# A Trainium2 kernel for a hybrid diffusion layer: fewer products for the token count, an earlier gather, and the turned picks and weights behind the first expert tiles

## Chip, cores and metric

The kernel runs on one core of one Trainium2 chip. The metric is the device time of one execution in microseconds (us). TensorE is called PE, VectorE DVE, ScalarE ACT, GpSimd POOL and SyncE SP, as in the profile.

## The reference, cut to what matters

One inference step of a network with one layer: adaptive norms, three mixers (a state space scan, attention, pooling), a merge, and a mixture of experts. 128 context tokens and 256 latent tokens pass through the same weights. The change lies in the router's end and the start of the experts:

```
scores = sigmoid(h @ w_router)                      # 384 tokens x 16 experts
biased = scores + b_router
group_score = sum(top_k(biased.reshape(4 groups, 4 experts), 2))
best = argmax(group_score)                          # one group of four experts for each token
idx = top_k(biased within the best group, 2)
gate = one_hot(idx) * (scores[idx] / sum(scores[idx]))
act = silu(h @ w_gate[e]) * (h @ w_up[e]) * gate[e] # D 2048, D_FF 512
out = sum over e of act @ w_down[e]
```

## The kernel before, in words

All matrices are fp32. A product with a weight tile is made of three single-pass products: weight and operand are each split into a high part (a copy rounded by ACT, `whi`) and a low part (the difference, by DVE, `wlo`), and high x high, high x low and low x high are added in PSUM. Weights come as tiles of 128x1024 (512 KB). They are loaded by SP into a ring of R = 6 buffers `raw`, and split into a ring of W = 3 pairs `whi`, `wlo`, LEAD = 2 tiles ahead of PE. A tile's buffer is loaded again when its low part is done; a pair is split again when PE has used it (`N.used`).

`out_phase` is the output projection. At its end the residual is scaled, turned to token-major by products with the identity, and the router's logits come out beside it. DVE then makes scores, ranks, the chosen experts and `gb` (`group_best`), which is 1 for each token's best group (L1835). PE counts tokens: for each of three token chunks of 128 and each of the four groups, `B[7]` receives the number of tokens of that group up to this one (a product with a triangle of ones for the own chunk, and with all ones for the chunks before, L1896), and the total per group (L1898). That is six and three fp32 products, each of which the trace shows as two instructions. DVE works on the gate weights meanwhile (L1837 to L1844) and then turns the counts into `N.slot`, the place of each token in its group, or -1 (L1846 to L1850).

`expert_rounds` is a block of its own: all engines meet at the border. Round r serves up to 128 tokens of each group; rounds 1 and 2 run only when a group has more than 128 or 256 tokens. A round begins with a head, and then handles the four groups one after the other (`group(i, half)`). The head does this:

- DVE subtracts 128 r from the slots (`E.sr`, L2036) and makes twelve picks (L2039): for group g and chunk c a 128x128 matrix that is 1 where a token has a slot. It goes group by group. POOL zeroes the picks of two groups beyond the fourth, since the gather always reads two groups at once.
- PE waits for all twelve, transposes them (L2227) into banks 0 to 3, and ACT copies them to `place` (L2000), which is used for the first time when the outputs of the first group are scattered back. Then PE multiplies the picks with the gate weights (L2231, twelve products with 16 columns, 24 instructions), and DVE copies four columns per group to `E.gws` (L2043), used for the first time by the activation of the first expert.
- PE gathers the tokens of the first group (`pick_block`, L2149 and L2150): sixteen blocks of six products with 256 columns, two blocks to a bank. ACT and DVE split each bank to `group_hi` and `group_lo` (L1971, L2047).

Then come 96 weight tiles per group. `t` is the number of the tile in the group. Lines written into the tile loop of each engine's `group` say what else is done in front of or behind which tile. A product with a tile is six matmuls with 512 columns (L2171 to L2173). The tiles 0 to 7 are the first expert's gate, 8 to 15 its up projection; the first down projection starts at tile 24.

Of the kernel before, what the change touches and what calls it, by code (L numbers as in the profile page):

```python
# [7 lines left out]
F32 = mybir.dt.float32  # L8
# [1588 lines left out]
class Experts:  # L1597


    def __init__(self, N):  # L1600
# [53 lines left out]
        self.den = sb("weight_sum", [P, NCH], F32)  # L1654
        self.cm = sb("most_f", [P, 1], F32)
        assert N.at <= kept_top
        N.at, N.top = after, kept_top
# [8 lines left out]
def out_phase(N, E):  # L1666
# [10 lines left out]
    s_mm, s_h, s_hh, s_hl, s_lg = [sem("out_" + n) for n in ("turned", "h", "h_hi", "h_lo", "logit_parts")]  # L1677
    s_lt, s_ex, s_gb, s_cu = [sem("out_" + n) for n in ("logits", "exp", "best", "cumsum")]
    units = [(q, c) for q in range(KB // 2) for c in range(NCH)]
# [9 lines left out]
    with nc.Block() as block:  # L1689
# [20 lines left out]
        @block.gpsimd  # L1710
        def _(pool):
            nc.gpsimd.memset(E.shift[:, :, :, P:P + NE], 0.0).then_inc(s_zero, 1)

        @block.scalar
        def _(act):
# [10 lines left out]
            for i in range(iters):  # L1726
                for t, (kind, _o) in enumerate(OUT_ORDER):
                    if kind == "own":
                        N.act_hi(act, i, body, t)
                    if t == ada_end + 1:  # L1730
                        ada_row(N, act, i)
                    if i == 0 and t == 1:
                        act.wait_ge(s_bt, 1)
                        A(E.rows[:, :], B[5][0:32, 0:P], ACT.Copy).then_inc(s_rows, 1)
                        act.wait_ge(s_mod, 1)
                    if i == 0 and t == 3:
                        A(E.turn[:, :, 0:P], N.ident[:, :].unsqueeze(1).to_broadcast([P, KB, P]), ACT.Copy).then_inc(s_turn, 1)
                    if i == 1 and t == 9:
                        act.wait_ge(s_cs, 1)
                        act.wait_ge(s_zero, 1)  # L1740
                        A(E.shift[:, :, 0, P:P + NE], two(B[5][:, 0:2 * NE]), ACT.Copy).then_inc(s_cl, 1)
                    if t - 1 in own_end:
                        of_block(4 * i + own_end.index(t - 1))
                    if t == 0 and i:
                        of_block(4 * i - 1)
# [11 lines left out]
        def _(dve):  # L1757
# [52 lines left out]
            for n, (q, c) in enumerate(units):  # L1810
# [6 lines left out]
                if n >= 2:  # L1817
# [17 lines left out]
            V.tensor_scalar(gb[:, :, :], gr[:, :, :], 0.5, None, ALU.is_lt).then_inc(s_gb, 1)  # L1835
            dve.wait_ge(s_gb, 1)
            st.chain(V.tensor_tensor(sel[:, :, :], sel[:, :, :],  # L1837
                                     gb[:, :, :].rearrange("p c g -> p (c g)").unsqueeze(2).to_broadcast([P, 12, 4]), ALU.mult))
# [14 lines left out]
        def _(pe):  # L1853
# [39 lines left out]
            pe.wait_ge(N.ada_sems[0], N.ada0 + iters - N.by_dve)  # L1893
            for c in range(NCH):
                for b in range(c + 1):
                    mm(B[7][:, c * NG:(c + 1) * NG], (E.tri if b == c else N.ones)[:, :], E.gb[:, b, :], start=(b == 0), stop=(b == c))  # L1896
            for b in range(NCH):
                last = mm(B[7][:, 16:16 + NG], N.ones[:, :], E.gb[:, b, :], start=(b == 0), stop=(b == NCH - 1))  # L1898
            last.then_inc(s_cu, 1)
# [17 lines left out]
def expert_rounds(N, E):  # L1917
# [18 lines left out]
    with nc.Block() as block:  # L1936
# [25 lines left out]
        def _(act):  # L1962
            most = []

            def run(r):
# [13 lines left out]
                def group(i, half):  # L1979
                    for t in range(GL):  # L1980
                        if i * body + half * GL + t + LEAD < 2 * body:
                            N.act_hi(act, i, body, half * GL + t)
                        if t < 4 and i + half:
                            out_high(i, half * GL - 1, t)
                        for j in range(4):
                            if t == GATE_END[j] + 2:
# [8 lines left out]
                        for p, (bank, _tiles, at) in enumerate(PICKS):  # L1995
                            if t == at and i * 2 + half < NG - 1:
                                group_high(picked(g0, i, half), p, bank, E.xhi[1 - half])
                for g in range(NG):
                    act.wait_ge(E.s_ptr, NG * r + g + 1)
                    A(E.place[:, g + 1, :], B[g][:, 0:T], ACT.Copy).then_inc(E.s_pl, 1)  # L2000
                if r:
# [20 lines left out]
        def _(dve):  # L2022
            most = []

            def run(r):
# [8 lines left out]
                st = Steps(dve, E.st_sem)  # L2034
                st.n = STEPS * r
                st.chain(V.tensor_scalar(E.sr[:, :, :], N.slot[:, :, :], float(-P * r), None, ALU.add))  # L2036
                for g in range(NG):
                    for c in range(NCH):
                        V.tensor_scalar(E.pick[:, c, g, :], N.iota[:, :], E.sr[:, c, g:g + 1], None, ALU.is_equal)\  # L2039
                            .then_inc(E.s_pick, 1)  # L2040
                dve.wait_ge(E.s_w, r + 1)
                for g in range(NG):
                    V.tensor_copy(E.gws[:, g, :], B[4][:, g * NE + 4 * g:g * NE + 4 * g + 4]).then_inc(E.s_ws, 1)  # L2043

                def group_low(n, p, bank, x, xh):
# [31 lines left out]
                def group(i, half):  # L2077
                    for t in range(GL):
                        if i * body + half * GL + t + LEAD < 2 * body:
                            N.dve_lo(dve, i, body, half * GL + t)  # L2080
                        if t < 4 and i + half:
                            out_low((i * 2 + (g0 + half - 1)) * 4, t)
                        if t == 5:
                            dve.wait_ge(E.s_act, i * 8 + ((g0 + half) * 4 + 1))
# [41 lines left out]
                rsqrt_steps(dve, nc, st, E.nv[:, :], E.ny[:, :], E.nt[:, :])  # L2126
                assert st.n == STEPS * (r + 1)
                V.tensor_tensor(E.diag[:, :, :], E.ny[:, :].unsqueeze(2).to_broadcast([P, NCH, P]), one, ALU.mult)\
# [8 lines left out]
        def _(pe):  # L2137
            most = []

            def run(r):  # L2140
# [41 lines left out]
                def group(i, half):  # L2182
                    pe.wait_ge(E.s_gl, picked(g0, i, half))
                    for t, (kind, j, u) in enumerate(FF_ORDER):
# [4 lines left out]
                        if i + half == 2:  # L2189
                            for m in LAST_SCATTER.get(t, ()):  # L2190
                                scatter(2, 0, m, (6, 7))
                        for jj in range(4):
                            if t == ACT_TR[jj]:
# [21 lines left out]
                        else:  # L2215
                            if u == 0:
                                pe.wait_ge(E.s_al, i * 8 + ((g0 + half) * 4 + j + 1))
                            if j == 0 and u % 2 == 0 and i + half:
                                pe.wait_ge(E.s_yl, (i * 2 + (g0 + half - 1)) * 4 + (u // 2 + 1))
                            elif j == 0 and u == 0 and r:  # L2220
                                pe.wait_ge(E.s_yl, g0 * 4)
                            product(i, half * GL + t, B[2 + u // 2][:, :], of_act(j), 2 * (u % 2), j == 0 and u % 2 == 0,
                                    j == 3 and u % 2 == 1)
                pe.wait_ge(E.s_pick, 12 * (r + 1))
                for g in range(NG):
                    for c in range(NCH):
                        last = nc.tensor.transpose(B[g][:, c * P:(c + 1) * P], E.pick[:, c, g, :].bitcast(F32), N.ident[:, :])  # L2227
                    last.then_inc(E.s_ptr, 1)
                for g in range(NG):
                    for c in range(NCH):  # L2230
                        last = nc.tensor.matmul(B[4][:, g * NE:(g + 1) * NE], E.pick[:, c, g, :].bitcast(F32), N.gate_w[:, c, :],  # L2231
                                                start=(c == 0), stop=(c == NCH - 1))
                last.then_inc(E.s_w, 1)
                pe.wait_ge(E.s_pl, g0 + NG)
                pe.wait_ge(E.s_zero, 1)
# [167 lines left out]
```

## Time and profile before

| | |
|---|---|
| median of 3 runs | 2137.48 us (2137.0 to 2142.66) |
| profiled execution, its own time | 2140.71 us |
| span of its trace | 2138.8 us |
| mean granted clock of PE in it | 0.977 |
| busy: PE, PE weight loads, DVE, ACT, POOL | 95%, 82%, 66%, 45%, 0% |
| read from memory, written | 455.06 MB, 4.00 MB |

The profiled execution is one run; its own time lies 3.2 us above the median. Times of instructions are counted from the span's start. The head of the expert stage lies between 1457 and 1488 us, its 384 tiles between 1488 and 2103, and the final norm behind them.

### The profile page before, as it was taken

The page shows a single profiled execution, that of the slowest core. Times are in us where ns is not written, and L with a number is a line of the kernel's source. Part 1 is how long each engine was busy: PE and PEld are TensorE (multiplying, and loading weights), DVE is VectorE, ACT ScalarE, POOL GpSimd, SP SyncE. Part 2 cuts the span into 40 slices and gives each one's busy share as a digit, 9 for nine tenths or more (in the row PEclk, how much of TensorE's full clock was granted, in tenths as well). Part 3 has the DMA queues.
Part 4 walks back from the last instruction along what each step waited for, and adds up shares of the span by engine and source line. Part 5 has one row for each costly group of instructions (what it writes and reads, how often), then busy time and mean ns, then how long its engine had stood idle before and what let it go on. Part 6 is the DMA issues. An engine that isn't in the chain of part 4 may idle for free. (4 is left out here: it accounts for less than half of the span.)

```text
span 2138.8 us, 28019 instructions
## 1 busy us (share of the span) xinstructions
PE 2023.4 (95%) x10972; PEld 1743.6 (82%) x10972; DVE 1408.9 (66%) x2046; ACT 952.5 (45%) x1364; POOL 7.8 (0%) x12
## 2 busy tenths in 40 slices
PE   7899999989999999999999969996999999999995
PEld 2299988977888899999999968886877877887774
DVE  1467675526454287774777744355889889889996
ACT  1333565321444232223322233343767667667773
POOL 0000000000000000000000000000000000000000
PEclk9999999999999999999999989997999999999998
DMA  9934343433434456554455566541989989999992
GB/s 370 394 122 146 111 133 105 128 106 148 141 112 148 177 194 209 208 186 164 140 205 197 204 204 238 197 158 49 335 306 354 316 311 338 312 315 340 350 347 103
DMA packets 133513, 460.97 MB, mean 216 GB/s; under 512 B 17568, under 2 KB 23520, under 8 KB 133248
## 3 DMA queue, kind: packets, MB, share of 16 engines
q1 hardware_dynamic: 133376, 459.12, 61.2%
q8 instruction: 89, 1.46, 0.3%
q14 instruction: 48, 0.39, 0.1%
HBM read 455.06 MB, written 4.00 MB: 215 GB/s over the span
## 5 line engine op out<-in xcount | busy, mean ns | idle before, releaser
L185 DVE TENSOR_TENSOR wlo<-raw,whi 128x1024 fp32r<-128x1024 f32 x640 | 779.8, 1224 | 527.6 <-ACT whi L179 506.0
L179 ACT ACTIVATE whi<-raw 128x1024 fp32r<-128x1024 f32 x640 | 678.7, 1060 | 852.1 <-PE bank L207 551.8
L205 PE MATMUL bank<-hhi,whi 128*128 128x384 f32 x1664 | 571.1, 343 | 8.6 <-DVE wlo L185 3.4
L207 PE MATMUL bank<-hhi,wlo 128*128 128x384 f32 x1664 | 560.3, 337 | 0.0
L206 PE MATMUL bank<-hlo,whi 128*128 128x384 f32 x1664 | 560.3, 337 | 0.0
L205 PEld LDWEIGHTS bank<-hhi,whi 128*128 128x128 f32 x1664 | 315.1, 189 | 38.8 <-issue 23.6
L206 PEld LDWEIGHTS bank<-hlo,whi 128*128 128x128 f32 x1664 | 315.4, 190 | 0.8
L207 PEld LDWEIGHTS bank<-hhi,wlo 128*128 128x128 f32 x1664 | 314.9, 189 | 0.0
L2171 PE MATMUL bank<-whi,group_hi 128*128 128x512 f32 x512 | 204.2, 399 | 7.5 <-DVE wlo L185 6.1
L2173 PE MATMUL bank<-wlo,group_hi 128*128 128x512 f32 x512 | 201.5, 394 | 0.0
L2172 PE MATMUL bank<-whi,group_lo 128*128 128x512 f32 x512 | 201.1, 393 | 0.0
L257 DVE SCALAR_TENSOR_TENSOR cond_parts<-raw,cond_padded,cond_parts 128x512 f32<-128x512 f32 x240 | 167.2, 747 | 1.1
L240 PE MATMUL bank<-raw,cond_padded 128*32 128x512 f32 x512 | 100.6, 638 | 34.9 <-DMA raw<-in_dense 18.7
L2171 PEld LDWEIGHTS bank<-whi,group_hi 128*128 128x128 f32 x512 | 96.1, 188 | 41.2 <-DVE wlo L185 17.2
L2173 PEld LDWEIGHTS bank<-wlo,group_hi 128*128 128x128 f32 x512 | 96.3, 188 | 21.1
L2172 PEld LDWEIGHTS bank<-whi,group_lo 128*128 128x128 f32 x512 | 96.3, 188 | 15.7
L2171 PE MATMUL bank<-whi,ff_act_hi 128*128 128x512 f32 x256 | 101.1, 395 | 1.5 <-DVE wlo L185 1.5
L2173 PE MATMUL bank<-wlo,ff_act_hi 128*128 128x512 f32 x256 | 100.8, 394 | 0.0
L2172 PE MATMUL bank<-whi,ff_act_lo 128*128 128x512 f32 x256 | 100.5, 393 | 0.0
L240 PEld LDWEIGHTS bank<-raw,cond_padded 128*32 128x32 f32 x512 | 15.0, 110 | 90.7 <-DMA raw<-in_dense 55.1
L205 PE MATMUL bank<-ssd_out_hi,whi 128*128 128x384 f32 x256 | 87.4, 341 | 0.0
L207 PE MATMUL bank<-ssd_out_hi,wlo 128*128 128x384 f32 x256 | 85.7, 335 | 0.0
(323 smaller groups left out, 2081.1 us busy)
## 6 DMA issues: line engine op xcount, KB each, us to landing
raw<-in_dense SPq DMA_DIRECT2D x448, 512.0 KB, 4.7
raw<-in_moe SPq DMA_DIRECT2D x384, 512.0 KB, 5.1
merged<-in_x SPq DMA_DIRECT2D x8, 768.0 KB, 7.6
cs_rows_bc<-cs_rows SPq DMA_DIRECT2D x8, 768.0 KB, 5.2
out_y<-y_normed SPq DMA_DIRECT2D x3, 768.0 KB, 4.9
shift_rows<-cs_rows SPq DMA_DIRECT2D x2, 1024.0 KB, 10.1
pool_w_sb<-in_pool_w SPq DMA_DIRECT2D x1, 1024.0 KB, 7.3
pool_inv_count<-in_pool_inv SPq DMA_DIRECT2D x1, 768.0 KB, 7.0
```

What stands on the lines that cost most here:

```text
L179: self.nc.scalar.activation(self.whi[:, k % W, :], self.raw[:, n % R, :], ACT.Copy).then_inc(self.hi_done, 1)
L185: self.nc.vector.tensor_tensor(self.wlo[:, k % W, :], self.raw[:, n % R, :], self.whi[:, k % W, :].bitcast(F32), ALU.subtract).then_inc(se ...
L205: self.nc.tensor.matmul(out, self.whi[:, s, c], xhi[:, k, :], start=(k == 0), stop=False)
L206: self.nc.tensor.matmul(out, self.whi[:, s, c], xlo[:, k, :], start=False, stop=False)
L207: last = self.nc.tensor.matmul(out, self.wlo[:, s, c], xhi[:, k, :], start=False, stop=(k == blocks - 1))
L240: last = N.nc.tensor.matmul(bank[j, :], N.cst[:, k, :], N.raw[:, n % R, c], start=(k < 4), stop=(k >= KB - 4))
L257: ops.scalar_tensor_tensor(out=out, in0=w, scalar=c, in1=out, op0=ALU.mult, op1=ALU.add).then_inc(N.s_part, 1)
L2171: nc.tensor.matmul(out, xh, N.whi[:, s, w], start=(first and kk == 0), stop=False)
L2172: nc.tensor.matmul(out, xl, N.whi[:, s, w], start=False, stop=False)
L2173: ins = nc.tensor.matmul(out, xh, N.wlo[:, s, w], start=False, stop=(last and kk == 1))
```

## The change

The count uses three products. DVE makes from `gb` a small tile `gx` with four columns for each of four rows: zero (set by POOL at the block's start), chunk 0, chunk 0 + chunk 1, and all three chunks. One product with the triangle covers all three chunks, one with ones adds the chunks before, and one gives the totals. In round 0 the picks read `N.slot` itself. The gather starts after six picks (groups 0 and 1). The transposes stand in front of tiles 1 and 2 of the first group, into banks 2 to 5, and the weight products in front of tile 3, into bank 6; ACT copies the places behind its split at t = 3 to 6, DVE the weights behind its split at t = 4. The wait for the places moves to the first down projection, which is the first to write banks 2 to 5 again.

```diff
+        self.gx = sb("group_best_summed", [P, 4, NG], F32)
...
+            nc.gpsimd.memset(E.gx[:, 0, :], 0.0).then_inc(s_zero, 1)
             nc.gpsimd.memset(E.shift[:, :, :, P:P + NE], 0.0).then_inc(s_zero, 1)
...
             V.tensor_scalar(gb[:, :, :], gr[:, :, :], 0.5, None, ALU.is_lt).then_inc(s_gb, 1)
             dve.wait_ge(s_gb, 1)
+            V.tensor_copy(E.gx[:, 1, :], gb[:, 0, :]).then_inc(s_gx, 1)
+            V.tensor_tensor(E.gx[:, 2, :], gb[:, 0, :], gb[:, 1, :], ALU.add).then_inc(s_gx, 1)
+            dve.wait_ge(s_gx, 2)
+            V.tensor_tensor(E.gx[:, 3, :], E.gx[:, 2, :], gb[:, 2, :], ALU.add).then_inc(s_gx, 1)
...
-            for c in range(NCH):
-                for b in range(c + 1):
-                    mm(B[7][:, c * NG:(c + 1) * NG], (E.tri if b == c else N.ones)[:, :], E.gb[:, b, :], start=(b == 0), stop=(b == c))
-            for b in range(NCH):
-                last = mm(B[7][:, 16:16 + NG], N.ones[:, :], E.gb[:, b, :], start=(b == 0), stop=(b == NCH - 1))
+            mm(B[7][:, 0:NCH * NG], E.tri[:, :], E.gb[:, :, :].rearrange("p c g -> p (c g)"), start=True, stop=False)
+            pe.wait_ge(s_zero, 2)
+            pe.wait_ge(s_gx, 3)
+            mm(B[7][:, 0:NCH * NG], N.ones[:, :], E.gx[:, 0:3, :].rearrange("p c g -> p (c g)"), start=False, stop=True)
+            last = mm(B[7][:, 16:16 + NG], N.ones[:, :], E.gx[:, 3, :], start=True, stop=True)
             last.then_inc(s_cu, 1)
...
+                        elif 3 <= t < 3 + NG and not i + half:
+                            place(t - 3)
...
-                for g in range(NG):
+                def place(g):
+
                     act.wait_ge(E.s_ptr, NG * r + g + 1)
-                    A(E.place[:, g + 1, :], B[g][:, 0:T], ACT.Copy).then_inc(E.s_pl, 1)
+                    A(E.place[:, g + 1, :], B[2 + g][:, 0:T], ACT.Copy).then_inc(E.s_pl, 1)
...
-                st.chain(V.tensor_scalar(E.sr[:, :, :], N.slot[:, :, :], float(-P * r), None, ALU.add))
+                if r:
+                    st.chain(V.tensor_scalar(E.sr[:, :, :], N.slot[:, :, :], float(-P * r), None, ALU.add))
+                slot = E.sr if r else N.slot
                 for g in range(NG):
                     for c in range(NCH):
-                        V.tensor_scalar(E.pick[:, c, g, :], N.iota[:, :], E.sr[:, c, g:g + 1], None, ALU.is_equal)\
+                        V.tensor_scalar(E.pick[:, c, g, :], N.iota[:, :], slot[:, c, g:g + 1], None, ALU.is_equal)\
                             .then_inc(E.s_pick, 1)
-                dve.wait_ge(E.s_w, r + 1)
-                for g in range(NG):
-                    V.tensor_copy(E.gws[:, g, :], B[4][:, g * NE + 4 * g:g * NE + 4 * g + 4]).then_inc(E.s_ws, 1)
...
+                        if t == 4 and not i + half:
+                            dve.wait_ge(E.s_w, r + 1)
+                            for g in range(NG):
+                                V.tensor_copy(E.gws[:, g, :], B[6][:, g * NE + 4 * g:g * NE + 4 * g + 4]).then_inc(E.s_ws, 1)
...
+                        if t in (1, 2) and not i + half:
+                            pe.wait_ge(E.s_pick, 12 * (r + 1))
+                            for g in (2 * t - 2, 2 * t - 1):
+                                for c in range(NCH):
+                                    last = nc.tensor.transpose(B[2 + g][:, c * P:(c + 1) * P], E.pick[:, c, g, :].bitcast(F32),
+                                                               N.ident[:, :])
+                                last.then_inc(E.s_ptr, 1)
+                        if t == 3 and not i + half:
+                            for g in range(NG):
+                                for c in range(NCH):
+                                    last = nc.tensor.matmul(B[6][:, g * NE:(g + 1) * NE], E.pick[:, c, g, :].bitcast(F32),
+                                                            N.gate_w[:, c, :], start=(c == 0), stop=(c == NCH - 1))
+                            last.then_inc(E.s_w, 1)
...
-                            elif j == 0 and u == 0 and r:
-                                pe.wait_ge(E.s_yl, g0 * 4)
+                            elif j == 0 and u == 0:
+                                pe.wait_ge(E.s_pl, g0 + NG)
+                                if r:
+                                    pe.wait_ge(E.s_yl, g0 * 4)
...
-                pe.wait_ge(E.s_pick, 12 * (r + 1))
-                for g in range(NG):
-                    for c in range(NCH):
-                        last = nc.tensor.transpose(B[g][:, c * P:(c + 1) * P], E.pick[:, c, g, :].bitcast(F32), N.ident[:, :])
-                    last.then_inc(E.s_ptr, 1)
-                for g in range(NG):
-                    for c in range(NCH):
-                        last = nc.tensor.matmul(B[4][:, g * NE:(g + 1) * NE], E.pick[:, c, g, :].bitcast(F32), N.gate_w[:, c, :],
-                                                start=(c == 0), stop=(c == NCH - 1))
-                last.then_inc(E.s_w, 1)
-                pe.wait_ge(E.s_pl, g0 + NG)
+                pe.wait_ge(E.s_pick, 12 * r + 2 * NCH)
                 pe.wait_ge(E.s_zero, 1)
```

## Rows read from the trace of the kernel before

**Rows 1.** The page: the span, and busy time of each engine.

```profile
span 2138.8 us, 28019 instructions
...
PE 2023.4 (95%) x10972; PEld 1743.6 (82%) x10972; DVE 1408.9 (66%) x2046; ACT 952.5 (45%) x1364; POOL 7.8 (0%) x12
```

**Rows 2.** Busy us and count by engine in a stretch; then clock, transfer share, GB/s.

```profile
1466.40:1474.00 7.60, 7.60 (x37) 7.60 (x37) 0.00 (x0) 1.96 (x4) 0.00 (x0) 0.50 0.12 49
1474.00:1478.69 4.69, 4.69 (x23) 4.69 (x24) 0.79 (x5) 0.38 (x1) 0.00 (x0) 0.50 0.00 0
1478.69:1487.00 8.31, 8.31 (x75) 8.31 (x75) 2.55 (x6) 2.30 (x6) 0.00 (x0) 1.00 0.01 2
1500.00:1510.00 10.00, 10.00 (x45) 7.89 (x44) 8.80 (x8) 8.04 (x9) 0.00 (x0) 1.00 1.01 387
```

**Rows 3.** The chain of waits through the head: start, length, what.

```profile
1463.90 2.45 DVE pick L2039 x12
1466.40 2.82 PE bank L2227 x12
1469.22 4.93 PE bank L2231 x24
...
1488.26 0.51 PE bank L2171
```

**Rows 4.** Timeline of DVE, 1457 to 1464: start, length, instruction, idle time before.

```profile
1457.70 0.21 DVE L1837 TENSOR_TENSOR selected<-selected,group_best 128x48 f32<-128x48 f32 x1
...
1458.84 0.21 DVE L1844 TENSOR_TENSOR half_gate_weights<-router_weights,weight_sum 128x48 f32<-128x48 f32 x1
1461.83 0.17 DVE L1846 TENSOR_TENSOR slot_in_group<-bank,group_best 128x12 f32<-128x12 f32 x1 [2.78 <-PE bank L1898]
...
1463.42 0.45 DVE L2036 TENSOR_SCALAR slot_this_round<-slot_in_group 128x12 f32<-128x12 f32 x1 [0.83 <-PEq L1689]
```

**Rows 5.** Timeline of PE: the end of the count, and the gather's start.

```profile
1460.30 1.42 PE L1898 MATMUL bank<-group_best,ones 128*128 128x4 f32 x6
...
1473.99 0.56 PE L2149 MATMUL bank<-pick,hhi 128*128 128x256 f32 x1
```

**Rows 6.** Timelines of ACT and DVE: the moved copies, and the first splits.

```profile
1467.34 0.49 ACT L2000 ACTIVATE place<-bank 128x384 fp32r<-128x384 f32 x1 [15.09 <-PE bank L2227]
...
1490.03 1.06 ACT L179 ACTIVATE whi<-raw 128x1024 fp32r<-128x1024 f32 x1 [1.33 <-PE bank L2173]
1491.40 1.06 ACT L179 ACTIVATE whi<-raw 128x1024 fp32r<-128x1024 f32 x1 [0.32 <-PE bank L2173]
...
1474.19 0.37 DVE L2043 COPY slot_weights<-bank 128x4 f32<-128x4 f32 x4 [7.85 <-PE bank L2231]
...
1491.12 1.23 DVE L185 TENSOR_TENSOR wlo<-raw,whi 128x1024 fp32r<-128x1024 f32 x1 [1.16 <-ACT whi L179]
```

**Rows 7.** PE's narrow products and clock elsewhere: timelines and stretches as above.

```profile
1516.16 0.60 PE L2197 MATMUL bank<-ident,ff_act 128*128 128x128 f32 x4
...
957.22 1.84 PE L267 MATMUL bank<-ones,cond_parts 128*128 128x1 f32 x16
...
959.80 0.63 PE L205 MATMUL bank<-hhi,whi 128*128 128x384 f32 x1 [0.74 <-PEq L1022]
...
959.87:966.70 6.83, 6.83 (x31) 6.83 (x32) 1.23 (x1) 1.89 (x2) 1.20 (x1) 0.75 0.88 314
...
1094.00:1202.00 108.00, 108.00 (x641) 108.00 (x640) 83.11 (x111) 28.50 (x32) 0.00 (x0) 1.00 0.58 200
...
1261.61 1.92 PE L240 MATMUL bank<-raw,cond_padded 128*32 128x512 f32 x4 [16.28 <-PEq L1541]
...
1265.64 0.69 PE L205 MATMUL bank<-hhi,whi 128*128 128x384 f32 x1
...
1267.07:1269.00 1.93, 1.93 (x13) 1.93 (x13) 0.00 (x0) 0.51 (x1) 0.00 (x0) 1.00 0.72 236
```

More of the change, by code:

```diff
@@ L1677, in out_phase @@
     s_mm, s_h, s_hh, s_hl, s_lg = [sem("out_" + n) for n in ("turned", "h", "h_hi", "h_lo", "logit_parts")]
-    s_lt, s_ex, s_gb, s_cu = [sem("out_" + n) for n in ("logits", "exp", "best", "cumsum")]
+    s_lt, s_ex, s_gb, s_gx, s_cu = [sem("out_" + n) for n in ("logits", "exp", "best", "best_sums", "cumsum")]
     units = [(q, c) for q in range(KB // 2) for c in range(NCH)]
@@ L1739, in _ @@
                         act.wait_ge(s_cs, 1)
-                        act.wait_ge(s_zero, 1)
+                        act.wait_ge(s_zero, 2)
                         A(E.shift[:, :, 0, P:P + NE], two(B[5][:, 0:2 * NE]), ACT.Copy).then_inc(s_cl, 1)
@@ L2034, in run @@
                 st = Steps(dve, E.st_sem)
-                st.n = STEPS * r
-                st.chain(V.tensor_scalar(E.sr[:, :, :], N.slot[:, :, :], float(-P * r), None, ALU.add))
+                st.n = STEPS * r - min(r, 1)
+                if r:
+                    st.chain(V.tensor_scalar(E.sr[:, :, :], N.slot[:, :, :], float(-P * r), None, ALU.add))
+                slot = E.sr if r else N.slot
                 for g in range(NG):
                     for c in range(NCH):
-                        V.tensor_scalar(E.pick[:, c, g, :], N.iota[:, :], E.sr[:, c, g:g + 1], None, ALU.is_equal)\
+                        V.tensor_scalar(E.pick[:, c, g, :], N.iota[:, :], slot[:, c, g:g + 1], None, ALU.is_equal)\
                             .then_inc(E.s_pick, 1)
-                dve.wait_ge(E.s_w, r + 1)
-                for g in range(NG):
-                    V.tensor_copy(E.gws[:, g, :], B[4][:, g * NE + 4 * g:g * NE + 4 * g + 4]).then_inc(E.s_ws, 1)
                 def group_low(n, p, bank, x, xh):
@@ L2126, in run @@
                 rsqrt_steps(dve, nc, st, E.nv[:, :], E.ny[:, :], E.nt[:, :])
-                assert st.n == STEPS * (r + 1)
+                assert st.n == STEPS * (r + 1) - 1
                 V.tensor_tensor(E.diag[:, :, :], E.ny[:, :].unsqueeze(2).to_broadcast([P, NCH, P]), one, ALU.mult)\
```

## The prediction

> **What bounds the kernel now.** I read the page first: TensorE (PE) is busy for 95% of the 2138.8 us span, VectorE (DVE) for 66% [rows 1]. Only the join between the output projection and the expert tiles is touched, so the page's mean says little. Next come the busy times by stretch around it [rows 2]. Three things are to be seen. From 1466.40 to 1478.69 the granted clock is 0.50, the 1.2 GHz level, although PE is 100% busy. From 1478.69 it is 1.00, the 2.4 GHz level. And in the tiles (1500 to 1510) PE is busy 10.00 of 10.00 us with the transfer engines at 1.01: nothing there can take more PE work for free.
>
> The chain of waits [rows 3] names what sets the time of the join: twelve picks on DVE, twelve transposes on PE, 24 narrow weight products on PE, the gather, and at 1488.26 the first expert product. The timelines of DVE [rows 4] and PE [rows 5] give the steps: the best groups are known just before 1457.70, the count then takes PE until 1461.72 (1460.30 + 1.42), DVE reads it at 1461.83, the next block starts at 1463.42, PE resumes at 1466.40 and gathers from 1473.99. All of these lie in a row with nothing beside them, so what leaves this row is worth its whole length.
>
> **The change, part by part.**
>
> *Count by fewer products.* Nine products (18 instructions) become three (six). Six took 1.42 us [rows 5]. The second product waits for three new DVE steps. DVE's six chained steps from 1457.70 to 1459.05 are 0.23 us apart [rows 4], so three more cost at most 0.69 us; one of them is not waited for, and I take 0.5 (an estimate). PE: first pair at 1457.7, second at about 1458.25, the end about 1459.3. DVE: its weight steps, now behind the three, end at 1459.05 + 0.5 = 1459.55, so DVE is the later of the two and the slots start at 1459.6 instead of 1461.83. Gain 2.25 us. The bounds are 2.0 (0.69 for the steps) and 2.5 (0.25).
>
> *No copy of the slots in round 0.* From 1463.42 to the first pick at 1463.90 are 0.48 us; the same 12-element kind took 0.17 at 1461.83 [rows 4]. The other 0.28 looks like the price of the first instruction in a new block, which the first pick will then pay. Gain 0.2, at most 0.48, at least 0.2.
>
> *Gather after six picks.* Twelve picks take 2.44 us [rows 3, 4], some 0.196 each after the first. The gather starts six picks earlier: 1.2 us. The other six run on DVE beside the gather, where DVE waited anyway.
>
> *Transposes and weights leave the head.* From 1466.40 to 1473.99 [rows 3, 5]: 7.6 us.
>
> Sum on the chain to the gather's start: 2.25 + 0.2 + 1.2 + 7.6 = 11.25 us; it would start near 1462.75. From there to the first product were 1488.26 - 1473.99 = 14.27 us, of which 4.69 at the lower clock. I keep this length. GpSimd zeroes the spare third of the pick tile at the start of the block, as before; no queue of SP or GpSimd is passed by any moved step.
>
> *What comes back in the tiles.* The same instructions now stand in front of tiles 1, 2 and 3, where PE is full. Prices at the upper clock: sixteen narrow fp32 products took 1.84 us (0.11 each after the last one's tail) and four transposes 0.60 (0.27 of it the tail of the last, so 0.11 each) [rows 7]. Hence 24 x 0.112 = 2.7 and 12 x 0.112 = 1.35, about 4.1 us together. The lower bound is nothing, if the tiles were bound by something else; the upper is their old 7.6 us, if the clock is low there. The row nearest is the full PE of 1500 to 1510, so I take 4.1.
>
> *ScalarE and DVE beside it.* ScalarE now copies four 128x384 places at tiles 3 to 6, 0.49 us each, and DVE four weight slices, 0.37 together, at tile 4 [rows 6]. The split of a tile starts when PE has left the tile three before it: ScalarE 1.06 us from 1490.03 to 1491.09, DVE 1.23 from 1491.12 to 1492.35, with PE due at the tile at about 1492.4. Tiles come every 1.37 us (1490.03, 1491.40), so two of them just cover the split and the slack is near nothing. A place behind a split makes 1.06 + 0.49 + some 0.1 = 1.65 against 1.37, that is 0.28 late per tile. At tile 3 the 2.7 us of narrow products cover it. At tiles 4, 5 and 6 the lag sums to 0.7 us, which PE waits once, unless PE is itself slow there. Behind the waiting DVE copy only the next splits are queued; the weights they wait for are PE's tile-3 work, done before DVE gets there, and the transposes find all picks done.
>
> *The clock.* The narrow products are 2.7 us of work with 16 columns each. In the head the clock stayed at 0.50 through 7.60 us of transposes and narrow products at 100% busy, and rose only in the gather [rows 2]. Sixteen narrow products at 957.22 were followed by 0.74 us of idle time, and over the next 6.83 us from 959.87 the mean clock was 0.75, that is 0.50 for half of it, 3.4 us, though dense products had begun at 959.80 [rows 7]. Three such blocks between 1094 and 1202, with dense work on both sides, kept the clock at 1.00 [rows 7], and so did three more between 808 and 915. Ours is half as long again and has transposes shortly before it, so I hold one dip of the same 3.4 us for somewhat more likely than none. Its price: the gather's instructions go 0.213 us apart at 0.50 (22 in 4.69 us) and 0.1135 at 1.00 [rows 2], so a dense stretch of 3.4 us loses 47%, 1.6 us. In it PE is slow, which covers most of ScalarE's lag: 0.3 is left of the 0.7.
>
> On the transposes the Trainium skill ("TensorE: Matmul & The Clock Gate", Part 4) says that they do not count as busy time in the same way. By that rule a dip behind tile 1 is possible too; a second dip would make the sum 1.6 us smaller, and one without it is what I price.
>
> Likeliest: 11.25 - 4.1 - 1.6 - 0.3 = 5.25 us. The profiled execution took 2140.71 us around its 2138.8 us of span, 3.2 above the median of the runs. The difference is the same on both scales, so 2137.48 - 5.25 = 2132.2 us, 0.25% less. Something within 0.3% (6.4 us) is about what a measurement of this kernel cannot tell from no change.
>
> **The rivals.**
>
> *No dip.* The narrow products sit between dense tiles and the clock holds, as in those six blocks. Then the lag is paid whole: 11.25 - 4.1 - 0.7 = 6.45 us, 2131.0. For it: those blocks. Against it: 2.7 us are longer than any of them.
>
> *The moved work is hidden.* The tiles are held up by the split's loop and by the loads (share 1.01 [rows 2]), and PE's extra work only takes the place of waiting. Then nearly all of 11.25 stays: 2126.5. Against it: PE shows no gap from 1500 to 1510.
>
> *The removed work was warm-up.* The clock may rise a set time after PE starts, whatever it does: from 1466.40 to 1478.69 are 12.3 us. Then the gather would run at 0.50 until 1462.75 + 12.3, 7.6 us more than now, and lose 7.6 x 0.47 = 3.6 us: 11.25 - 3.6 - 6.0 = 1.65, 2135.8. Against it: after a long idle stretch PE restarted at 1261.61, its dense products began at 1265.64, and the clock was up from 1267.07, 1.4 us after them [rows 7]. The Trainium skill (same page, Part 1, "What's actually happening") calls the warm-up a budget of time and not a number of matmuls; by that rule, taken alone, this is the case to expect.
>
> *Slower than before: the dip stays.* If the tiles behind the narrow products don't bring the clock back at once, each further 3.4 us costs 1.6. From (11.25 - 4.1 - 0.3) / 1.6 = 4.3 such stretches on, some 15 us at 0.50, the kernel is slower than before; with nine it would stand at 2145.0. For it: the head's long stay at 0.50. Against it: after 959.87 and by 1267.07 dense work brought it back within 3.4 us.
>
> *The count is no shorter.* If the new steps or the start of the block hold DVE as long as before, 2.25 us fall away: 5.25 - 2.25 = 3.0, 2134.5.
>
> **How the numbers follow.** One dip 0.42, no dip 0.29, hidden 0.08, warm-up 0.10, count no shorter 0.07, slower 0.04. The unknown phase of the clock's rise moves the likeliest by about 1.3 us either way (the gather had 4.69 us at 0.50, others 1.4), so its own range is 2130.5 to 2134. The range that leaves out the hidden case's core and the slower one goes from 2128.5 to 2135.8. Faster by over 0.3%, below 2131.1: all of hidden, just over half of no dip, a quarter of one dip, 0.08 + 0.16 + 0.11 = 0.35, and I say 0.36. Slower by over 0.3%: 0.03. The rest, 0.61, is within 0.3%.
>
> **What the profile of the changed kernel would show.** The count: six instructions on PE, DVE reading them about 2.1 us after the best groups. The gather: first instruction some 5 us after that, near 1462.75 on the old scale, clock 0.50 and then 1.00 within 1.5 to 5 us. First product 11.2 us earlier than at 1488.26. Transposes 0.11 us apart before tiles 1 and 2, weights before tile 3. A stretch of 3.4 us at 0.50 starting in or just behind the weights, or none. PE waits for DVE's split around tiles 7 to 9, up to 0.7 us. From tile 10 on the same rhythm as before. The prediction is wrong if the gather is cold much longer, if PE had waits in the first tiles that the moved work fills, or if the dip lasts.

## The result and the profile after

The changed kernel took 2134.74 us (median of 20 runs, 2130.99 to 2142.05), the kernel before 2141.72 (20 runs, 2136.49 to 2145.24). The ratio is 0.9974, with a 95% interval of 0.9965 to 0.9983: 0.26% less, 5.6 us, between 3.6 and 7.5. The profiled execution took 2133.73 us around a span of 2131.9. So the kernel is faster, by about what was forecast for the likeliest case (5.25 us), but this is clear of no change, where the prediction gave 0.61 to a change too small to tell. The forecast of 2132.2 us as a whole time started from a median of three runs of the kernel before, 2137.48; its median over twenty is 4.2 us higher, so the differences are compared here and not the whole times.

The page after, against [rows 1]; the columns are the same:

```profile
span 2131.9 us, 27999 instructions
...
PE 2019.6 (95%) x10960; PEld 1739.9 (82%) x10960; DVE 1408.2 (66%) x2048; ACT 951.9 (45%) x1364; POOL 7.9 (0%) x13
```

Of the change the page shows little more than the counts: PE has twelve instructions fewer, DVE two more, POOL one more. The part ahead of the change differs in length from execution to execution, and the best groups are found 1.28 us later in this one than in the one before (1458.77 against 1457.49). All stages below are therefore counted from the start of the instruction that finds the best groups ("best" for short). DVE's timeline after, against [rows 4]:

```profile
1458.77 0.17 DVE L1837 TENSOR_SCALAR group_best<-group_rank 128x12 f32<-128x12 f32 x1
1458.98 0.17 DVE L1839 COPY group_best_summed<-group_best 128x4 f32<-128x4 f32 x1
1459.06 0.15 DVE L1840 TENSOR_TENSOR group_best_summed<-group_best 128x4 f32<-128x4 f32 x1
1459.25 0.16 DVE L1842 TENSOR_TENSOR group_best_summed<-group_best_summed,group_best 128x4 f32<-128x4 f32 x1
1459.33 0.20 DVE L1843 TENSOR_TENSOR selected<-selected,group_best 128x48 f32<-128x48 f32 x1
...
1460.69 0.17 DVE L1852 TENSOR_TENSOR slot_in_group<-bank,group_best 128x12 f32<-128x12 f32 x1
...
1462.28 2.52 DVE L2050 TENSOR_SCALAR pick<-slot_numbers,slot_in_group 128x128 fp32r<-128x128 f32 x12 [0.83 <-PEq L1690]
```

The three new steps take 0.35 us (1458.98 to 1459.33), since two of them aren't waited for and start 0.08 us after the one ahead. The slots start at best + 1.92 and not + 4.34, with no idle time before them: DVE is now the later one, as foreseen.

PE's timeline after, against [rows 5, 3]:

```profile
1459.97 0.57 PE L1904 MATMUL bank<-group_best_summed,ones 128*128 128x4 f32 x2
1463.68 0.58 PE L2160 MATMUL bank<-pick,hhi 128*128 128x256 f32 x1 [3.14 <-DVE pick L2050]
...
1477.24 0.51 PE L2182 MATMUL bank<-whi,group_hi 128*128 128x512 f32 x1 [0.93 <-DVE group_lo L2054]
...
1478.75 0.82 PE L2207 MATMUL bank<-ident,pick 128*128 128x128 f32 x6
...
1480.80 0.82 PE L2207 MATMUL bank<-ident,pick 128*128 128x128 f32 x6
...
1482.84 2.75 PE L2213 MATMUL bank<-half_gate_weights,pick 128*128 128x16 f32 x24
1485.44 0.48 PE L2182 MATMUL bank<-whi,group_hi 128*128 128x512 f32 x1
...
1486.91 0.39 PE L2182 MATMUL bank<-whi,group_hi 128*128 128x512 f32 x1
```

The last line is the start of tile 4, which in the kernel before is this one:

```profile
1493.90 0.39 PE L2171 MATMUL bank<-whi,group_hi 128*128 128x512 f32 x1
```

The gather starts at best + 4.91, before at + 16.50: 11.6 us earlier. The first expert product comes 13.56 us behind it, before 14.27. Then the moved work: from the start of tile 0 to the start of tile 4 are 9.67 us (1477.24 to 1486.91), before 5.64 (1488.26 to 1493.90). It costs 4.03 us, and nothing behind it waits: the next tiles are 1.37, 1.38, 1.39 and 1.39 us apart. The stretches, against [rows 2]:

```profile
1463.60:1466.77 3.17, 3.09 (x14) 3.09 (x15) 1.20 (x7) 0.12 (x1) 0.00 (x0) 0.50 0.75 295
1466.77:1476.10 9.33, 9.33 (x84) 9.33 (x82) 2.97 (x7) 2.57 (x7) 0.00 (x0) 1.00 0.00 0
1482.80:1485.45 2.65, 2.65 (x26) 2.61 (x25) 1.80 (x2) 1.44 (x2) 0.00 (x0) 1.00 0.74 226
```

The clock is 1.00 from 3.1 us into the gather on, and stays there through the weight products. ScalarE after, against [rows 6]:

```profile
1487.17 1.06 ACT L179 ACTIVATE whi<-raw 128x1024 fp32r<-128x1024 f32 x1 [2.63 <-PE bank L2184]
1488.13 0.47 ACT L2009 ACTIVATE place<-bank 128x384 fp32r<-128x384 f32 x1
1488.54 1.06 ACT L179 ACTIVATE whi<-raw 128x1024 fp32r<-128x1024 f32 x1
1489.51 0.47 ACT L2009 ACTIVATE place<-bank 128x384 fp32r<-128x384 f32 x1
```

A copy starts 0.10 us before the split ahead of it ends, and the next split 0.06 us before the copy ends, so split and place take 1.37 us together, just a tile's time. Where 0.28 us of delay per tile were expected there is none.

### The profile page after: what moved, and what is told of

Read it like the earlier page. It is cut to its first block and busy times, and to the rows that moved or that the text cites. A ratio compares the mean times of both kernels' runs of the same rounds, so it can differ in the third digit from the quotient of the medians.

```text
span 2131.9 us, 27999 instructions
## 1 busy us (share of the span) xinstructions
PE 2019.6 (95%) x10960; PEld 1739.9 (82%) x10960; DVE 1408.2 (66%) x2048; ACT 951.9 (45%) x1364; POOL 7.9 (0%) x13
## 5 line engine op out<-in xcount | busy, mean ns | idle before, releaser
L205 PE MATMUL bank<-hhi,whi 128*128 128x384 f32 x1664 | 572.0, 344 | 8.2 <-DVE wlo L185 3.1
L205 PEld LDWEIGHTS bank<-hhi,whi 128*128 128x128 f32 x1664 | 316.3, 190 | 38.2 <-issue 23.0
L240 PEld LDWEIGHTS bank<-raw,cond_padded 128*32 128x32 f32 x512 | 14.8, 109 | 91.7 <-DMA raw<-in_dense 55.6
L205 PE MATMUL bank<-ssd_out_hi,whi 128*128 128x384 f32 x256 | 87.3, 341 | 0.0
```

The lines of the kernel that those rows point to most:

```text
L205: self.nc.tensor.matmul(out, self.whi[:, s, c], xhi[:, k, :], start=(k == 0), stop=False)
L240: last = N.nc.tensor.matmul(bank[j, :], N.cst[:, k, :], N.raw[:, n % R, c], start=(k < 4), stop=(k >= KB - 4))
```

## The experiments

The head and its surroundings, in us from best to the start of the slots, of the gather, of tile 0 and of tile 4, and to the final norm's first step on DVE. "Tail" says whether the clock fell for 3.4 us between 2089 and 2098, among the last tiles. The part ahead of best is not in the table; from the last product with `hhi` (L205 in the kernel before) to best are 30.6 us in all fourteen executions, so neither the count nor the fillers below move best itself. From tile 4 to the final norm are 622.8 to 623.3 us in the six executions without a dip behind tile 4 and without added work there (before, e1, after, e9, e11, e6).

| kernel | slots | gather | tile 0 | tile 4 | final norm | tail |
|---|---|---|---|---|---|---|
| before | 4.34 | 16.50 | 30.77 | 36.41 | 659.60 | no |
| before again (e12) | 4.33 | 16.50 | 31.12 | 36.76 | 660.97 | yes |
| count only (e1) | 1.92 | 14.08 | 28.35 | 33.96 | 656.90 | no |
| after | 1.92 | 4.91 | 18.47 | 28.14 | 651.47 | no |
| after again (e9) | 1.93 | 4.92 | 19.56 | 29.22 | 652.53 | no |
| after again (e10) | 1.93 | 4.92 | 18.68 | 28.33 | 653.83 | yes |
| after again (e11) | 1.93 | 4.92 | 19.71 | 29.36 | 652.24 | no |
| old count (e2) | 4.34 | 7.33 | 21.01 | 30.67 | 656.71 | yes |
| weights twice (e3) | 1.93 | 4.92 | 19.77 | 35.84 | 659.92 | no |
| places twice (e4) | 1.93 | 4.92 | 19.89 | 30.73 | 653.92 | no |
| narrow filler (e5) | 1.93 | 5.04 | 19.47 | 29.12 | 653.31 | yes |
| dense filler (e6) | 1.92 | 4.91 | 17.00 | 26.64 | 649.41 | no |
| gap and pieces (e7) | 1.93 | 4.92 | 19.58 | 28.17 | 653.79 | yes |
| filler, gap and pieces (e8) | 1.92 | 4.92 | 17.00 | 25.58 | 650.38 | yes |

**e1, the count alone.** The kernel before, with the count of after:

```diff
+            V.tensor_copy(E.gx[:, 1, :], gb[:, 0, :]).then_inc(s_gx, 1)
...
-                    mm(B[7][:, c * NG:(c + 1) * NG], (E.tri if b == c else N.ones)[:, :], E.gb[:, b, :], start=(b == 0), stop=(b == c))
...
+            mm(B[7][:, 0:NCH * NG], E.tri[:, :], E.gb[:, :, :].rearrange("p c g -> p (c g)"), start=True, stop=False)
...
```

> The kernel before with the shorter count alone. Measured by the stretch from the best groups to the final norm (659.6 us in the profile before, 651.4 after). Theory A (the count is worth what it takes off the chain, 2.4 us, whatever stands behind it): 657.2, give or take 1.3 for the moment at which the clock rises in the gather; whole time 2.4 us below before. Theory B (the count is no shorter, or its gain is lost at the border of the blocks): 659.6.

Slots at + 1.92, gather 2.42 us earlier (14.08), tile 0 2.42 us earlier, stretch 656.90. Timed: ratio 0.9977 (0.9961 to 0.9993), 4.9 us with 1.5 to 8.4, which is too wide to say more. Theory A holds.

**e2, the old count in the changed kernel.**

```diff
-            V.tensor_copy(E.gx[:, 1, :], gb[:, 0, :]).then_inc(s_gx, 1)
...
-            mm(B[7][:, 0:NCH * NG], E.tri[:, :], E.gb[:, :, :].rearrange("p c g -> p (c g)"), start=True, stop=False)
...
+                    mm(B[7][:, c * NG:(c + 1) * NG], (E.tri if b == c else N.ones)[:, :], E.gb[:, b, :], start=(b == 0), stop=(b == c))
...
```

> The changed kernel with the nine old products and without the three new steps of DVE. Theory A (the parts add up): the stretch is 2.4 us longer than after, 653.8 us, and the gather starts 7.3 us after the best groups instead of 4.9. Theory B (without the three steps DVE is earlier and the count's old length is partly hidden): under 652.5.

Slots + 4.34 and gather + 7.33, 2.42 us later than after: the parts add up to the hundredth. The stretch is 656.71 and not 653.8, but 2.7 us of the difference lie behind tile 4, where this execution had a dip. Ratio 0.9980 (0.9965 to 0.9996), which by itself tells e2 neither from e1 nor from after.

**e3, the weight products twice.**

```diff
-                            for g in range(NG):
+                            for g in [*range(NG), *range(NG)]:
```

> The changed kernel with the 24 narrow instructions in front of tile 3 done twice, 5.4 us in one piece; the result is the same. Theory A (narrow products don't keep the clock up, which in the profile after was only chance): a dip of about 3.4 us at 0.50 in or behind the block, and the stretch is 651.4 + 2.7 + 1.6 = 655.7 us or more. Theory B (narrow products at full busy time keep the clock): clock 1.00 throughout, 651.4 + 2.7 = 654.1 us. Theory C (the moved products are hidden by ScalarE and VectorE): 651.4.

The timeline of PE in it:

```profile
1483.17 7.94 PE L2213 MATMUL bank<-half_gate_weights,pick 128*128 128x16 f32 x48
```

and its stretches, columns as in [rows 2]:

```profile
1486.23:1496.47 10.24, 10.24 (x37) 9.10 (x38) 1.43 (x5) 1.55 (x3) 0.00 (x0) 0.53 0.24 79
1496.50:1500.00 3.50, 3.50 (x17) 2.77 (x16) 2.44 (x4) 3.50 (x5) 0.00 (x0) 1.00 0.64 163
```

The clock fell 2.5 us into the block, at 1485.7, and stayed down for 10.2 us, over the rest of the narrow products and two tiles. Tile 5 starts 18.52 us after tile 0, in the profile after 11.04: 7.5 us more, of which 2.7 are the products and 4.8 the clock. Theory A, and three times the dip that it priced. This is the mechanism of the rival on the slower side, seen here with narrow work twice as long. It is one execution: its stretch to the final norm is as long as that of before (659.92 against 659.60), but the ten timed runs are faster than before, ratio 0.9981 (0.9966 to 0.9996). So it is not shown that a fall of this length is usual in e3.

**e4, each place copied twice.**

```diff
+                    A(E.yhi[:, g * 512:g * 512 + T], B[2 + g][:, 0:T], ACT.Copy)
                     A(E.place[:, g + 1, :], B[2 + g][:, 0:T], ACT.Copy).then_inc(E.s_pl, 1)
```

> The changed kernel with a second copy of each place, into a tile that nobody reads yet, on ScalarE at tiles 3 to 6. Theory A (split and one copy just fill ScalarE's 1.38 us per tile, since copies start before the one ahead ends): now 1.06 + 2 x 0.41 = 1.9 us against 1.38, at three tiles, so PE waits about 1.4 us for splits around tiles 7 to 9 and the stretch is 652.8 us. Theory B (the ring of three has room for it): no wait, 651.4 us.

The tiles from tile 3 on start 2.64, 1.78, 1.37, 1.38, 1.66, 1.64 and 1.49 us apart; after has 1.47, 1.37, 1.38, 1.39, 1.39, 1.43, 1.39. The last three are ScalarE's lag, 0.6 us in all (the expectation had 1.4, from 1.9 us for a split with two copies; the splits start 1.69 to 1.74 us apart there, since the copies overlap each other too); the first two are something else, as the stretches of e4 show:

```profile
1486.45:1489.15 2.70, 2.70 (x26) 2.70 (x25) 1.75 (x2) 1.82 (x3) 0.00 (x0) 0.99 0.68 206
1489.15:1492.56 3.41, 3.41 (x10) 2.63 (x10) 0.00 (x0) 0.58 (x1) 0.00 (x0) 0.50 0.81 274
1492.60:1500.00 7.40, 7.28 (x31) 5.32 (x30) 5.80 (x10) 6.91 (x12) 0.00 (x0) 1.00 0.54 153
```

This is the dip of the prediction: 3.4 us at 0.50 directly behind the weight products, whose stream on PE is that of after. It cost 1.17 + 0.41 = 1.58 us, and it covered part of ScalarE's lag. So the dip exists and had the forecast price, but the profile after didn't have it. The second copies can't be its cause: the first place is copied twice at 1487.67, and the next pair, at 1492.95, comes when the clock is up again, while nothing was added to PE. The lag appears only when ScalarE has two copies per tile.

**e5 and e6, fillers.** Work that nobody reads in PE's idle time from the router's last product to the gather: 60 before the wait for the best groups, 8 behind the count, 6 before the wait for the picks. The dense form is shown; the narrow one (27, 3 and 3 products) multiplies `N.ident` with `N.ones[:, 0:NE]`.

```diff
+def fill(N, count):
+
+    nc = N.nc
+    for _ in range(count):
+        nc.tensor.matmul(N.bank[1][:, 0:T], N.hhi[:, 0, 0:P], N.hhi[:, 0, :], start=True, stop=True)
...
+            pe.wait_ge(s_hh, NCH)
+            fill(N, 60)
             pe.wait_ge(s_gb, 1)
...
```

> The changed kernel with work for TensorE that nobody reads in its idle time between the router's last product and the gather: fp32 products with 16 columns, 27 + 3 + 3 of them (66 instructions), into a bank that is free. Theory A (narrow products don't hold or raise the clock, columns do): the clock falls as before and rises 1.5 to 5 us after the gather's start; first expert product 18.3 to 20 us after the best groups. Theory B (any busy time counts, so the removed head was warm-up): clock 1.00 through the gather, first product at 16.9 us.

> The same idle time filled with single-pass products of 384 columns, 60 + 8 + 6. Theories A and B: clock 1.00 from the router to the tiles, the gather's 96 instructions 0.1135 us apart, first expert product 4.9 + 10.8 + 1.2 = 16.9 us after the best groups, against 18.5 in the profile after and 19.8 in two others; whole time 2 to 3 us below the changed kernel. Theory C (the added products delay the count or the gather through the queue): slots later than 1.92 us or gather later than 4.92 us after the best groups.

The narrow filler on PE, and the stretches from just before its beginning to the gather's end (the gather starts at 1467.59):

```profile
1451.31 7.66 PE L1671 MATMUL bank<-ones,ident 128*128 128x16 f32 x54
...
1449.00:1455.80 6.80, 6.71 (x54) 6.17 (x53) 6.80 (x20) 5.09 (x18) 0.00 (x0) 0.98 0.01 2
1455.90:1467.59 11.69, 7.34 (x33) 7.02 (x32) 9.50 (x41) 0.24 (x1) 0.74 (x1) 0.50 0.07 11
1467.59:1472.86 5.27, 5.27 (x25) 5.27 (x26) 1.55 (x7) 0.38 (x1) 0.00 (x0) 0.52 0.45 179
1472.90:1481.00 8.10, 8.10 (x73) 7.99 (x71) 2.55 (x6) 2.30 (x6) 0.00 (x0) 1.00 0.01 2
```

and of the dense one (the gather starts at 1466.42):

```profile
1449.00:1461.50 12.50, 11.81 (x68) 11.30 (x68) 11.64 (x36) 4.61 (x17) 0.00 (x0) 1.00 0.00 1
1461.50:1466.40 4.90, 3.75 (x20) 3.08 (x20) 3.69 (x21) 0.00 (x0) 0.75 (x1) 1.00 0.12 24
1466.42:1478.50 12.08, 11.15 (x96) 10.95 (x96) 4.52 (x14) 3.58 (x9) 0.00 (x0) 1.00 0.20 79
```

Up to 1451.4 PE still has the router's products; from there on the narrow ones keep it busy without a gap, and 4.1 us later, near 1455.5, the clock fell all the same. That is 7.0 us before best; in the eleven executions without a filler it fell 6.2 to 9.6 us before best. The filler ran out at 1458.97, 3.6 us before the best groups, so PE was idle for 3.8 us behind it, but the clock was down by then. The gather began at 0.50 and stayed there for 5.0 us. With the dense filler the clock never fell, and tile 0 starts at best + 17.00 where 16.9 was expected. So narrow work in this place did nothing for the clock, against the rival "the removed work was warm-up". The two fillers differ in the width of their products and also in their kind (fp32 products of two instructions against single-pass ones); which of the two matters was not tested. The narrow filler also delayed the gather by 0.12 us. In the traces the dense one is worth 1.5 to 2.7 us against the four executions of after. Timed, its ratio to before is 0.9956 (0.9944 to 0.9968), whose interval still touches that of after, so the gain over after is not shown by time. e5 has one execution and no ratio.

**e7 and e8, the moved work elsewhere.** Nine transposes go between the gather and tile 0, where PE waits 0.93 us for the last split, three in front of tile 2; the weights go in four pieces of six instructions in front of tiles 1 to 4. e8 has the dense filler too.

```diff
+                        if t == 2 and not i + half:
+                            turn(3)
+                        if 1 <= t <= NG and not i + half:
+                            g = t - 1
+                            for c in range(NCH):
...
+                pe.wait_ge(E.s_pick, 12 * (r + 1))
+                for g in range(3):
+                    turn(g)
...
```

> The changed kernel with nine of the twelve transposes in TensorE's wait between the gather and the first tile, three in front of tile 2, and the weight products in four pieces of six instructions in front of tiles 1 to 4. Theory A (the wait takes them for nothing, and pieces of 0.7 us between dense tiles don't let the clock fall): first product as late after the gather as before, tiles 0 to 4 longer by 27 x 0.112 = 3.0 us than without moved work instead of 4.0, clock 1.00 in the tiles; stretch 650.4 us at the same phase of the clock. Theory B (the transposes delay the last split of the gather, or the clock dips in the tiles too): first product 0.5 us later, or 1.6 us lost in the tiles.

> Both at once: dense filler, transposes in the wait, weights in four pieces. Theory A: first product 16.9 us after the best groups, tile 4 at 16.9 + 5.6 + 3.0 = 25.5 us (28.1 in the profile after), stretch to the final norm 648.8 us (651.4); whole time below before by 0.45 to 0.5%, 10 us. Theory B (the clock still dips somewhere in the head): some 1.6 us more.

From tile 0 to tile 4 are 8.59 us in e7 and 8.58 in e8, 1.1 less than in after, and tile 0 in e8 is where it is in e6. The timeline of e8 shows the transposes end just where the tile begins:

```profile
1478.45 1.15 PE L2205 MATMUL bank<-ident,pick 128*128 128x128 f32 x9
1479.54 0.50 PE L2192 MATMUL bank<-whi,group_hi 128*128 128x512 f32 x1
...
1481.04 0.73 PE L2224 MATMUL bank<-half_gate_weights,pick 128*128 128x16 f32 x6
```

and the stretch of its first tiles:

```profile
1479.50:1488.10 8.60, 8.60 (x52) 7.47 (x52) 4.90 (x4) 4.34 (x6) 0.00 (x0) 1.00 0.53 137
```

Theory A in both up to tile 4 (28.17 and 25.58, the latter expected at 25.5). Behind it both executions had the dip near the end. Ratio to before: e7 0.9969 (0.9956 to 0.9983), e8 0.9960 (0.9945 to 0.9975), where 0.45 to 0.5% less was expected and 0.40% was measured. e6 and e8 beat before and the intervals touch or cross that of after; e6 and e8 can't be told apart by time, though e8's first tiles are 1.06 us shorter in the traces.

**e9 to e12, the same kernels again.**

> The changed kernel once more, unaltered, for one more look at its clock. Theory A (the clock's rise and dips depend on where a run's stretches happen to fall, so they differ between executions of one kernel): the gather stays at 0.50 for anything from 1.5 to 5 us, the first product stands 17.9 to 20 us after the best groups, and a dip at the weights, worth 1.6 us, shows in some executions and not in others; without it tile 4 starts 9.67 us after tile 0, with it 11.2. Theory B (they belong to the kernel): 18.5 and 9.67 us as in the profile after.

> As the run before it: theory A says that the three differ by up to 2 us to the first product and that a dip may show; theory B that all are alike.

> As the two runs before it. With them, eight executions with the 24 narrow instructions in one piece will have been seen; in the five so far one had a dip there. If three of three have it, it is the usual case, as the prediction had it; if none or one, it is the exception.

> The kernel before once more. Theory A: gather 16.5 us after the best groups as in its profile, first product 14.0 to 14.9 us after the gather's start (14.27 there), no dip in the first tiles; stretch to the final norm 659.2 to 660.2 us, or 1.5 to 3 us more with a dip near 2095.

Theory A for the rise, not for the dip: gather and slots repeat to 0.01 us, while the first product moves between + 18.47 and + 19.71 (13.6 to 14.8 us behind the gather; before: 14.27 and 14.62). No execution of the three had a dip at the weights. With after, e2, e4, e5 and e6 that is one in eight. The clock rose 3.1, 5.4, 2.8 and 5.1 us into the gather (after, e9, e10, e11), and 4.7 us in both executions of before. These four have one execution each, so only their stages are compared and not their times.

## Why the prediction came out as it did

The step that failed is the choice of the usual case in the sum. It took off one dip of 1.6 us and a lag of 0.3 us, and called the 5.25 us that were left too small to tell. In the traces of after both terms are nothing, and the terms that did occur add up to 7.6 us; the other error is the bound of 0.3% for what can be told. The terms one by one:

*Count.* Forecast 2.25 us, measured 2.42 (e1, e2). DVE was the later engine, as foreseen; its three steps cost 0.35 us instead of 0.5.

*Picks.* From the block's start on DVE to the gather: 1.40 us, before 2.98 + 7.59. Forecast was a gain of 0.2 + 1.2, measured 1.58. Here the first-instruction price of 0.28 us did not pass to the picks: twelve took 2.52 us against 2.44.

*Transposes and weights out of the head.* 7.59 us, as forecast. The gather's start comes to 11.6 us instead of 11.25.

*What comes back.* Forecast 4.1 at the upper clock, measured 4.03. The rival "hidden" is refuted: PE paid all of it. What moving these instructions gains is therefore the clock: the same instructions took 7.59 us at 0.50 and 4.03 at 1.00.

*ScalarE's lag.* Forecast 0.7, or 0.3 beside a dip; measured none. The mis-sized term is the 0.1 us that was added between split and copy: in the trace they overlap by 0.10 us, and the copy and the next split by 0.06. e4 shows that the argument about the ring was sound, one copy per tile below the point at which it bites.

*The clock.* The likeliest case had one dip at the weights. Its place, length and price were right where it occurred (e4: 3.4 us, 1.58 us); its chance was not: 0.42 against 0.29 without, and one in eight was seen. The moment of the rise in the gather is not a gain: it varies over 1.2 us between executions of one kernel.

*The sum.* Without dip and lag it is 11.6 - 4.0 = 7.6 us. The means over four executions of after and two of before agree: 7.8 us less at tile 4 (36.59 to 28.76), of which 0.25 is the moment of the rise (14.19 against 14.45 us from gather to tile 0), and 7.8 at the final norm (660.29 to 652.52), or 7.5 when the one execution of each with a dip near the end is left out. The two terms that were priced in and absent, 1.6 and 0.3, made it 5.25, inside 0.3%; that they were taken as the usual case is why 0.61 went to "no change that can be told". The second error is the bound itself: the interval from twenty runs of each kernel is 0.09% to either side, and even 5.25 us would have been clear of that. The timed difference, 5.6 us (3.6 to 7.5), is lower than the 7.6 of the traces and its interval ends just below them; the difference of the medians is 7.0. What varies elsewhere (the dip near the end, 1.1 to 2.9 us in six of fourteen executions, and the part ahead of best, whose length varied by 5.6 us) is as large as this gap or larger. Whether anything besides it holds back the last 1 to 2 us stays open. So that the timed 5.6 us lie this near to the forecast 5.25 is luck: the sum was 2.3 us short of what the traces of the changed stages show, 1.9 of it by two terms that did not occur, and the whole time fell short of the traces by about as much.

*The rivals.* No dip was the case that came true, but without the 0.7 us of lag that it priced in. Warm-up: that rival had the gather at 0.50 until 12.3 us after its start, and in the four executions of after the clock was up 2.8 to 5.4 us after it, though the 7.6 us of work ahead of it were gone; e5 adds that narrow work ahead of the gather did not bring the rise forward. By the Trainium skill ("TensorE: Matmul & The Clock Gate", Part 1) warm-up is a budget of time and not a number of matmuls; the 12.3 us that the rival took for this time are not borne out, and in e5 PE was busy from 1451.4 to the fall near 1455.5 without the clock being held. The same page's Part 4, on transposes that don't count as busy, was not tested by itself: the transposes in front of tiles 1 and 2 were followed by no dip in any run.

## What to carry to other kernels

Count a move out of a serial head as its full length there minus its price at the upper clock where it lands; both came out within about 3% of their forecast. In these runs the clock stayed down through narrow fp32 products in the head (before) and fell during them (e3, e5), so keep each piece of them short between dense tiles. Filling idle time ahead of a dense stretch with dense work kept the clock up in both executions that were traced (e6, e8). Before adding a gap between two instructions of one engine, look at two neighbours in the trace: they may overlap.

## What the runs showed of the hardware

- Narrow fp32 products (128x16) that kept PE busy without a gap: the clock fell to 0.50 after 4.1 us of them, and was up again 5.0 us into the gather (e5). Doubled from 2.7 to 5.4 us of work inside the tiles, in the one execution traced (e3), the clock fell 2.5 us into them and stayed at 0.50 for 10.2 us, a loss of 4.8 us, 47%. The single block of 2.7 us kept 1.00 in seven of eight executions and had 3.4 us at 0.50 behind it in one (e4).
- The moment of the rise differs between executions of one kernel: 13.56 to 14.79 us from the gather's start to the first product in four executions of after, with the rise itself 2.8 to 5.4 us into the gather; 12.09 us with the clock up throughout (e6).
- ScalarE starts a copy of 128x384 0.10 us before a split of 128x1024 ahead of it ends; DVE two unchained steps of four columns 0.08 us apart.
- The clock can also fall among the last tiles: six of fourteen executions, 1.1 to 2.9 us lost in each, in kernels of both kinds. In e10 PE was busy for 2.49 of the 4.34 us ahead of the fall at 2089.34, waiting for DVE's merge of the outputs.
